# Projections of the mixing stage: three products of rounded parts, or one plain fp32 product

### What does this kernel compute?

```python
h = rms_norm(x, g_pre_mix)
proj = h @ w_in                       # r, k, v, low-rank inputs, q, k, v of attention, gates
y_a = rwkv7_time_mix(p_rwkv, ...)     # token shift, then a delta-rule recurrence over all tokens
y_b = chunk_attention(q, k, v, rel_bias)
mixed = sigmoid(z_ga) * (y_a @ w_branch_a) + sigmoid(z_gb) * (y_b @ w_branch_b)
x = x + rms_norm(mixed @ w_out, g_post_mix)
m = rms_norm(mem, g_mem)              # cross-attention into 256 memory tokens: w_kv_mem projects m
...                                   # then a SwiGLU feed-forward
```

### Which lines change?

The activations are kept once in fp32 (`act`) in place of `act_hi` and `act_lo`; weight blocks are used as they are loaded, from a ring of five. Each projection is one plain fp32 product per weight tile and span. The blocks r and aq take the core's own 129 or 128 tokens, from a copy `h_own`. VectorE sets both halves of the inverse's diagonal blocks, ahead of its last transpose. In slots 12 to 17 TensorE's fillers go ahead of the inverse's products. In the first phase ScalarE takes the even tiles out of PSUM and VectorE the odd ones.

```diff
-PAIR_BLOCKS = ("k", "v", "ak", "r", "aq", "av")
+PAIR_BLOCKS = ("k", "v", "ak", "av", "r", "aq")
-RAWS, SPLITS = 2, 2
+RAWS = 5
-PE_SCAN = {... 16: ["QE"], 17: ["H"]}
+PE_SCAN = {... 16: ["QE", "H"]}
-PE_NEXT.update({12: ["r0", "r1"], 13: ["aq0", "aq1"]})
+PE_NEXT.update({12: ["r"], 13: ["aq"]})
...
     if slot == 12:
-        return found + state[:1] + filler[:1] + state[1:] + filler[1:]
+        return state[:1] + filler + state[1:] + found
     if slot == 13:
-        return found + state[:2] + filler[:1] + state[2:] + filler[1:]
+        return state[:2] + filler + found + state[2:]
     if slot == 14:
-        return found + filler
+        return filler + (["Y"] if after else []) + found
+    if slot > 14:
+        return filler + found
     return state + found + filler
...
             for g in range(2):
-                for kt in range(KT):
+                for kt in range(0, KT, 2):
                     act.wait_ge(transposed, g * KT + kt + 1)
-                    nc.scalar.activation(e.hi[:, kt, cols(g)], bank(kt), ACT.Copy, scale=gain).then_inc(hi_made, 1)
+                    nc.scalar.activation(e.h[:, kt, cols(g)], bank(kt), ACT.Copy, scale=gain).then_inc(even_made, 1)
...
-                for kt in range(KT):
-                    vec.wait_ge(hi_made, g * KT + kt + 1)
-                    nc.vector.scalar_tensor_tensor(out=e.lo[:, kt, cols(g)], in0=bank(kt), ...)
+                for kt in range(1, KT, 2):
+                    vec.wait_ge(transposed, g * KT + kt + 1)
+                    nc.vector.tensor_scalar(e.h[:, kt, cols(g)], bank(kt), ...)
...
         def project(name, i, kts, spans):
-            if kts[0] == 0:
-                pe.wait_ge(w_lo, blk + 1)
+            w = loaded(pe, name, i)
             for kt in kts:
                 for b, cols in enumerate(spans):
-                    mm(to, whi[:, s, kt], e.hi[:, kt, cols], start=kt == 0, stop=False)
-                    mm(to, whi[:, s, kt], e.lo[:, kt, cols], start=False, stop=False)
-                    last = mm(to, wlo[:, s, kt], e.hi[:, kt, cols], start=False, stop=kt == KT - 1)
+                    last = mm(banks[b][:, 0:cols.stop - cols.start], w[:, kt], e.h[:, kt, cols], start=kt == 0, stop=kt == KT - 1)
...
-                spans = {..., "r": [slice(SEQ - RECENT, SEQ)], "aq": [slice(SEQ - RECENT, SEQ)]}
+            elif name in ("r", "aq"):
+                w = loaded(pe, name, i)
+                tokens = slice(0, P + 1) if name == "r" else slice(1, P + 1)
+                for kt in range(KT):
+                    last = mm(banks[0][:, tokens], w[:, kt], e.h_own[:, kt, tokens], start=kt == 0, stop=kt == KT - 1)
...
-        def split(b):                      # ScalarE
-                go(whi[:, b % SPLITS], raw[:, b % RAWS], ACT.Copy).then_inc(w_hi, 1)
-        def split(b):                      # GpSimd
-                tt(wlo[:, b % SPLITS], raw[:, b % RAWS], whi[:, b % SPLITS].bitcast(F32), ALU.subtract).then_inc(w_lo, 1)
-        def set_inverse(i):                # GpSimd
-            on_diagonals(nc.gpsimd, 1).then_inc(t_set, 1)
...
             elif name == "blocks":         # VectorE
+                filled_with(vec, "out", i)
+                for j in range(2):
+                    on_diagonals(nc.vector, j).then_inc(t_set, 1)
                 nc.vector.transpose(TT32[:]..., T32[:]...).then_inc(inv, 1)
-                vec.wait_ge(inv, n + INVERSE_OPS)
-                filled_with(vec, "out", i)
-                on_diagonals(nc.vector, 0).then_inc(t_set, 1)
```

More of the change, by code:

```diff
@@ L90 @@
 BLOCKS = len(BLOCK_ORDER)
-BLOCK_NAMES = {name for name, _ in BLOCK_ORDER}
-RAWS, SPLITS = 2, 2
+RAWS = 5
 SQRT_SET, SIGMOID_SET, EXP_SET, SILU_SET = "sqrt_and_others", "sigmoid_and_others", "natural_log_exp_and_others", "silu_and_others"
 SLOTS = 18
-PE_SCAN = {0: ["A"], 2: ["B"], 4: ["TV"], 7: ["own"], 9: ["TB"], 10: ["TQ"], 11: ["TK"], 12: ["X32"], 13: ["D32"], 14: ["F", "ownF"], 15: ["KE", "ownK", "ownQ"], 16: ["QE"], 17: ["H"]}
+PE_SCAN = {0: ["A"], 2: ["B"], 4: ["TV"], 7: ["own"], 9: ["TB"], 10: ["TQ"], 11: ["TK"], 12: ["X32"], 13: ["D32"], 14: ["F", "ownF"], 15: ["KE", "ownK", "ownQ"], 16: ["QE", "H"]}
 PE_ATT = {1: ["sc"], 3: ["avT"], 5: ["pT0"], 6: ["pT1"], 7: ["out"], 8: ["bon"]}
@@ L111 @@
 PE_MEMORY = {8: ["mT0", "mT1"], 9: ["mk0", "mk1"], 10: ["mk2", "mk3"], 11: ["mv0", "mv1"], 12: ["mv2", "mv3"], 13: ["mV0"], 14: ["mV1"], 15: ["l1"], 16: ["l2"]}
-PARTS = {"k": 8, "v": 8, "ak": 4, "av": 4, "r": 2, "aq": 2}
+PARTS = {"k": 8, "v": 8, "ak": 4, "av": 4}
 ONE, X_, T_, U_ = "1", "X", "T", "U"
@@ L136, in steps_at @@
 def steps_at(i, slot):
[L138 to L143, removed]
+    scan, after = 1 <= i <= PAIRS, i >= 2
+    found = PE_SCAN.get(slot, []) + PE_ATT.get(slot, []) if scan else []
+    if i < PAIRS:
+        found = found + (PE_UP if i else PE_UP_FIRST).get(slot, [])
+    if i == PAIRS:
+        found = found + PE_MEMORY.get(slot, [])
     state = PE_STATE.get(slot, []) if after else []
     filler = PE_NEXT.get(slot, []) if i < PAIRS else []
[L146 to L149, removed]
     if slot == 12:
-        return found + state[:1] + filler[:1] + state[1:] + filler[1:]
+        return state[:1] + filler + state[1:] + found
     if slot == 13:
-        return found + state[:2] + filler[:1] + state[2:] + filler[1:]
+        return state[:2] + filler + found + state[2:]
     if slot == 14:
-        return found + filler
+        return filler + (["Y"] if after else []) + found
+    if slot > 14:
+        return filler + found
     return state + found + filler
@@ L191, in hybrid_block @@
         e.ident = e.consts[:, C_ID:C_ID + P]
-        e.h_own = e.sb("h_own", [P, KT, P])
+        e.h_own = e.sb("h_own", [P, KT, P + 1])
         e.y_tok = e.sb("y_tok", [P, D])
@@ L206, in hybrid_block @@
             e.par = e.sb("par", [P, Q_N], ctx=mix)
-            e.hi = e.sb("act_hi", [P, KT, SEQ], F32R, mix)
-            e.lo = e.sb("act_lo", [P, KT, SEQ], F32R, mix)
+            e.h = e.sb("act", [P, KT, SEQ], ctx=mix)
             e.w_raw = e.sb("w_raw", [P, RAWS, KT, P], ctx=mix)
-            e.w_hi, e.w_lo = (e.sb(n, [P, SPLITS, KT, P], F32R, mix) for n in ("w_hi", "w_lo"))
             e.w_in = [e.sem(f"w_in{s}") for s in range(RAWS)]
-            e.w_high, e.w_low = e.sem("w_high", "w_low")
             norm_phase(e)
@@ L232, in norm_phase @@
         x_in = [e.sem(f"x_in{i}") for i in range(NT)]
-        par_in, rel_in, squared, ms_made, sd_made, rs_made, x_normed, transposed, hi_made, lo_made, ext_made = e.sem(
-            "par_in", "rel_in", "squared", "ms_made", "sd_made", "rs_made", "x_normed", "transposed", "hi_made", "lo_made", "ext_made")
+        par_in, rel_in, squared, ms_made, sd_made, rs_made, x_normed, transposed, even_made, odd_made, ext_made = e.sem(
+            "par_in", "rel_in", "squared", "ms_made", "sd_made", "rs_made", "x_normed", "transposed", "even_made", "odd_made", "ext_made")
         bank = lambda kt: e.ps[kt % 8]
@@ L243, in _ @@
             sp.dma_start(ext[:, 511:511 + REL], d["rel_rev"]).then_inc(rel_in, 16)
-            for b in range(SPLITS):
+            for b in range(RAWS):
                 sp.dma_start(e.w_raw[:, b], d["wblocks"][b]).then_inc(e.w_in[b], 16)
@@ L269, in _ @@
             for g in range(2):
-                for kt in range(KT):
+                for kt in range(0, KT, 2):
                     act.wait_ge(transposed, g * KT + kt + 1)
                     gain = e.par[:, Q_PRE + kt:Q_PRE + kt + 1]
-                    nc.scalar.activation(e.hi[:, kt, cols(g)], bank(kt), ACT.Copy, scale=gain).then_inc(hi_made, 1)
-            for b in range(SPLITS):
-                act.wait_ge(e.w_in[b], 16)
-                nc.scalar.activation(e.w_hi[:, b], e.w_raw[:, b], ACT.Copy).then_inc(e.w_high, 1)
+                    nc.scalar.activation(e.h[:, kt, cols(g)], bank(kt), ACT.Copy, scale=gain).then_inc(even_made, 1)
         @block.vector
@@ L296, in _ @@
             for g in range(2):
-                for kt in range(KT):
-                    vec.wait_ge(hi_made, g * KT + kt + 1)
[L299 to L307, removed]
+                for kt in range(1, KT, 2):
+                    vec.wait_ge(transposed, g * KT + kt + 1)
+                    nc.vector.tensor_scalar(e.h[:, kt, cols(g)], bank(kt), e.par[:, Q_PRE + kt:Q_PRE + kt + 1], None, ALU.mult).then_inc(odd_made, 1)
         @block.tensor
@@ L315, in _ @@
                     if g:
-                        pe.wait_ge(lo_made, kt + 1)
+                        pe.wait_ge(odd_made if kt % 2 else even_made, kt // 2 + 1)
                     for t in range(4):
@@ L324 @@
 PRODUCTS = ["kk", "b", "bt", "kq", "kp", "kt", "rt", "rk"]
-ACT_SCAN = {0: ["A"], 4: ["TV"], 9: ["TB"], 10: ["TQ"], 11: ["TK"], 13: ["D32"], 14: ["F", "ownF"]}
+ACT_SCAN = {0: ["A"], 4: ["TV"], 9: ["TB"], 10: ["TQ"], 11: ["TK"], 14: ["F", "ownF"]}
 ACT_ATT = {1: ["exp0", "exp1"], 2: ["scale0", "scale1"], 3: ["avT"], 5: ["pT0"], 6: ["pT1"], 7: ["out"], 8: ["bon"]}
@@ L331 @@
```

(140 more changed lines are left out.)

### What does the profiler show before the change?

How to read it: one execution, slowest core, us unless ns; L and a number is a source line. 1 busy time by engine, 2 the same in 40 slices (tenths; PEclk the granted TensorE clock), 3 DMA queues, 4 the chain that set the end, 5 groups by cost and what they waited for, 6 DMA issues and landing times. The chain is left out here.

```text
span 1031.0 us, 20658 instructions; the slowest of 8 cores (1019.8 to 1031.0 us)
## 1 busy us (share of the span) xinstructions
PE 877.3 (85%) x8766; PEld 722.3 (70%) x8766; DVE 572.0 (55%) x1089; ACT 496.8 (48%) x713; POOL 292.3 (28%) x132
## 2 busy tenths in 40 slices
PE   2798989989989989998998998679758676679977
PEld 2578779679769778777778867568644565469965
DVE  2321771872772681682583583553356776159866
ACT  5344653453562562463463364354235455258764
POOL 0127327226317217218127136207003200000000
PEclk9899999999999998998999998869967888679989
DMA  7313202212212202212112021203069794059993
GB/s 227 116 61 93 92 34 86 74 32 82 74 34 80 78 24 83 66 41 79 57 56 73 22 67 53 84 1 123 2 206 323 259 329 135 3 181 320 325 333 135
DMA packets 37803, 117.08 MB, mean 114 GB/s; under 512 B 4016, under 2 KB 5056, under 8 KB 37584
## 3 DMA queue, kind: packets, MB, share of 16 engines
q1 hardware_dynamic: 31360, 101.07, 29.9%
q10 hardware_dynamic: 6352, 14.69, 4.5%
HBM read 115.17 MB, written 5.82 MB: 117 GB/s over the span
## 5 line engine op out<-in xcount | busy, mean ns | idle before, releaser
L551 PE MATMUL banks<-act_hi,w_hi 128*128 128x512 f32 (+2 forms) x736 | 269.7, 366 | 11.8 <-PEq L227 6.7
L552 PE MATMUL banks<-act_lo,w_hi 128*128 128x512 f32 (+2 forms) x736 | 250.7, 341 | 0.0
L553 PE MATMUL banks<-act_hi,w_lo 128*128 128x512 f32 (+2 forms) x736 | 250.3, 340 | 0.0
L484 POOL TENSOR_TENSOR w_lo<-w_raw,w_hi 128x1024 fp32r<-128x1024 f32 x57 | 136.8, 2401 | 335.5 <-ACT w_hi L774 335.5
L551 PEld LDWEIGHTS banks<-act_hi,w_hi 128*128 128x128 f32 x736 | 145.0, 197 | 43.4 <-issue 21.1
L1496 DVE TENSOR_TENSOR tail_w_low<-tail_w_ring,tail_w_high 128x1024 fp32r<-128x1024 f32 (+1 forms) x130 | 143.8, 1123 | 49.4 <-ACT tail_w_high L1384 44.1
L553 PEld LDWEIGHTS banks<-act_hi,w_lo 128*128 128x128 f32 x736 | 145.2, 197 | 12.0
L552 PEld LDWEIGHTS banks<-act_lo,w_hi 128*128 128x128 f32 x736 | 145.9, 198 | 11.1 <-issue 1.9
L1384 ACT ACTIVATE tail_w_high<-tail_w_ring 128x1024 fp32r<-128x1024 f32 (+1 forms) x130 | 120.6, 928 | 67.4 <-PE banks L1275 30.1
L1273 PE MATMUL banks<-tail_w_high,tail_act_high 128*128 128x352 f32 (+1 forms) x216 | 84.1, 389 | 18.5 <-DVE tail_w_low L1496 16.4
L1063 DVE TENSOR_TENSOR lane_products<-a_lanes,inverse_lanes 128x126 f32<-128x126 f32 (+22 forms) x248 | 94.1, 379 | 6.1
(11 more groups left out here) (265 smaller groups left out, 1371.0 us busy)
## 6 DMA issues: line engine op xcount, KB each, us to landing
tail_w_ring<-in_units SPq DMA_DIRECT2D x70, 512.0 KB, 10.3
w_raw<-in_wblocks SPq DMA_DIRECT2D x59, 512.0 KB, 3.6
tail_w_ring<-in_ffn_units SPq DMA_DIRECT2D x64, 352.0 KB, 7.5
bias_scratch<-ext_scratch SPq DMA_DIRECT2D x8, 640.0 KB
bias<-bias_scratch ACTq DMA_DIRECT2D x8, 640.0 KB, 4.0
x_tok<-in_x_win SPq DMA_DIRECT2D x8, 512.0 KB, 11.7
tail_gain_rows<-in_g_rows ACTq DMA_DIRECT2D x7, 512.0 KB, 15.3
inverse_lanes<-in_inv_start ACTq DMA_DIRECT2D x8, 256.0 KB, 2.6
```

The costliest lines, as they stand in the source:

```text
L484: tt(wlo[:, b % SPLITS], raw[:, b % RAWS], whi[:, b % SPLITS].bitcast(F32), ALU.subtract).then_inc(w_lo, 1)
L551: mm(to, whi[:, s, kt], e.hi[:, kt, cols], start=kt == 0, stop=False)
L552: mm(to, whi[:, s, kt], e.lo[:, kt, cols], start=False, stop=False)
L553: last = mm(to, wlo[:, s, kt], e.hi[:, kt, cols], start=False, stop=kt == KT - 1)
```

### What were the times without the change?

| | |
|---|---|
| median of 3 runs | 1034.86 us (1031.76 to 1097.62) |
| profiled execution | 1032.85 us, span 1031.0 us on its slowest core |
| spans of the 8 cores | 1019.8 to 1031.0 us |
| busy: TensorE products / VectorE / ScalarE / GpSimd | 877.3 / 572.0 / 496.8 / 292.3 us |
| products L551, L552, L553 | 736 each, 366, 341 and 340 ns |
| GpSimd's low parts of weights, L484 | 57, 136.8 us in all |
| ScalarE's high parts of weights, L774 | 57, 60.1 us in all |

### What was expected?

TensorE was taken to set the pace in the pair loop. Added products of 82 us, less 22, 10 and 14, gave +36, less 8 for shorter waits: +28, so 1063 us, between 1035 and 1090.

### What happened to the run time?

Slower: a run takes 4.4% more time than it did.

The changed kernel took 1083.12 us (median of 6, 1075.51 to 1157.55) against 1033.61 us before (median of 6); the ratio is 1.044, 95% interval 1.041 to 1.048: slower. The profiled execution took 1082.46 us. In some executions, this one among them, one die (here cores 0 to 3, median span 1075.4 us against 1064.7) runs longer at a lower granted clock, and the ratio leaves these out (means of the others: 1079.4 against 1033.8 us, 45.6 us apart).

What follows compares the result with a forecast made beforehand.

Steps and rivals of the forecast that it cites:

- Columns: TensorE, pair loop: plain products cost more time per column than three rounded ones; +9 us per pair, +72 for eight.
- slow first steps: TensorE: each run of rounded products begins with 0.34 us in place of 0.23, about 16 times a pair; -14 us.
- The wait behind the inverse: TensorE, pair loop: the 24.1 us wait for GpSimd's half of the diagonal blocks should mostly go; -22 us.
- shorter waits elsewhere: Kernel places not named: waits get shorter, some 8 us off the sum of +36.
- The start: First product no longer waits for rounded parts, 11.8 us of idle time; counted as -10 us.
- the LoRA and memory blocks: Products of these blocks, counted beside the eight pairs: about 10 us more.
- the way to the other side: New order closes nearly all 4.3 us idle per pair and operand type changes cost more, offsetting the columns: near 1040 us.

### Why was the prediction right in direction and short in size?

The kernel became 4.4% slower, about 45 us. The plain products gave TensorE about 40 us more work in the pair loop. The new order was to remove its waiting there, which with the time at the lower clock behind it was worth about as much, but the waiting came back under another name. The changed kernel with one wait added, which holds GpSimd's next products until the inverse of the current pair is done, took 1035.54 us, 1.000 (0.997 to 1.003) times the kernel before. So the collision of GpSimd's products with VectorE's inverse is what turned a change of no effect into a loss; that is the main cause.

- **Columns, sized too high: right in kind.** The prediction added 72 us for eight pairs and took 14 us off for slow first steps, +58. Measured per pair at full clock: eight groups of four 512-column products at +0.68 us (2.95 to 3.63), eight of 320 at +0.31 (1.93 to 2.24), and r and aq at 1.98 us each in place of 3.26: +5.4 us, 43 us for eight pairs and 37 for the seven of the loop. The busy time gives a little more: 533.5 us in the loop at clock 1.00 with GpSimd held back, against 507.2 us before, of which up to 16 us (an estimate from the granted clock, 0.97 of 538 us) were time lost at 1.2 GHz; that is up to 42 us for seven pairs. Most of the difference to the forecast is in the term for slow first steps: a group of twelve rounded products takes 0.17 to 0.19 us more than its products (2.95 against 12 x 0.23 = 2.76 us), where 0.11 was counted, 9 us over eight pairs. A plain product of 512 columns (3.63 / 4 = 0.91 us) costs as much as four rounded ones (0.23 us each) and replaces three. The Trainium skill, "FP8 and Floating Point Precision", section "TensorE Precision Notes", gives four passes for true fp32; the trace agrees, with 0.91 us against 0.23.
- **The wait behind the inverse: the step that failed.** The prediction said that TensorE's 24 us of waiting for GpSimd's half of the diagonal blocks would mostly go and counted -22 us, with 8 us more for shorter waits elsewhere. That wait went, and waits for VectorE of 20.0 and 5.7 us came: 30.8 us of idle time in the loop before, 29.0 us after. What the prediction did not follow was GpSimd's queue. Before, GpSimd's half of the inverse stood ahead of its products for the next pair (b, bt and kq) and so kept them back until VectorE was done. Without it they start as soon as the key is normed, in the middle of VectorE's last inverse steps, and each of three steps of 0.2 us took 2.26 to 2.38 us, the length of one product of GpSimd (2.35 us). With GpSimd held back these steps took 0.2 us again, and TensorE idled for 3.5 us in the loop: 27 us less than before, close to the 30 that were counted. The Trainium skill, "SBUF — State Buffer", section "Who interferes with whom", says that a VectorE instruction with two SBUF inputs contends with a GpSimd instruction that reads SBUF, and that the port pair the two share is an exclusive lock; the trace agrees, with 2.26 to 2.38 us in place of 0.2.
- **What a wait costs: left out.** The prediction priced a wait by its length. Behind 3.7 us of waiting TensorE ran 10.4 us at a granted clock of 0.53 (a share of full speed), so r took 3.74 us in place of 1.98. In the loop, the changed kernel against the one with GpSimd held: 25.5 us of idle time and another 17.5 us of busy time for the same products. The kernel before had paid about as much for its own waits (the 16 us above), so this term hardly adds to the measured 45 us; with the cheaper columns it is why the kernel with GpSimd held comes out even, where the prediction's sum, with its waits gone, still had +28 us.
- **The two halves apart.** The plain products with the order of before took 1051.67 us (1.018), the new order with rounded products 1051.25 us (1.018). The second would have been a small gain without the collision: with GpSimd held it took 1026.67 us (0.994). Plain against rounded products cost 2.6% in the new order as it is (1.044 to 1.018), and 0.6% with GpSimd held (1.000 to 0.994), where the rounded kernel in turn waits for GpSimd's low parts (21.2 us).
- **The start: right in kind.** -10 us were counted, from 11.8 us of idle time ahead of rounded products. Some 7 us of these lay ahead of the first one, the rest at later places; without them the first product started 7.3 us earlier (28.9 against 36.2). Ahead of the first key norms nothing is left of it (72.9 and 72.6 us), since the longer products of the first pair and of the first LoRA block stand there too.
- **The number.** The forecast was +28 us (1063 us); 45 came. Two errors went against each other: the columns 10 to 15 us too high, and 30 us of waits counted off, of which 2 went. 28 - 15 + 28 = 41, or 46 with the smaller correction; the LoRA and memory blocks, for which 10 us were counted, were not measured by themselves. The direction owes something to luck: had the waits gone as forecast, the kernel would have ended where the one with GpSimd held did, at no change. That end, near 1040 us, the prediction named as the way to the other side.

### What carries over to other kernels?

When a change takes work out of an engine's queue, read what stood behind that work: it will start earlier, and beside something new; here a wait on a finished inverse gave back 4% that the freed queue had cost. Short VectorE steps on two SBUF operands are the ones to check beside GpSimd's long operations: in a timeline they stand out as steps of 0.2 us that take about as long as the other engine's (2.3 us here). Running the two halves of a change apart need not name the cause: here each half cost 1.8% and the whole 4.4%, and only the timelines of three engines, and then one added wait, told what the loss was made of.

### What did the runs show of the hardware?

Each GpSimd operation held up one VectorE step: with b, bt and kq back to back on GpSimd, three successive steps of 0.2 us took 2.3 us each, 7 us in all. With b alone beside the steps (the new order with rounded products) one step took 2.40 us and the next ones 0.2. Two diagonal-block operations beside GpSimd took 5.83 us in place of 1.95. TensorE's waits of 3.35 us (before) and 3.7 us (after) were followed by 6.0 us at a granted clock of 0.50 and 10.4 us at 0.53; with GpSimd held back and no such wait the loop's mean was 1.00. A plain fp32 product of 128 columns took 0.25 us with its two weight loads, close to the 0.23 us that the rate of the 512-column products gives.
